# RMSNorm passes placed inside neighbouring matmul loops, in a decoder layer on eight cores

**Profile.** How to read it: one execution, slowest core, us unless ns; L and a number is a source line. 1 busy time by engine, 2 the same in 40 slices (tenths; PEclk the granted TensorE clock), 3 DMA queues, 4 the chain that set the end, 5 groups by cost and what they waited for, 6 DMA issues and landing times.

```text
span 3794.6 us, 41453 instructions; the slowest of 8 cores (3748.9 to 3794.6 us)
## 1 busy us (share of the span) xinstructions
PE 2619.3 (69%) x15255; PEld 1394.1 (37%) x15460; DVE 1270.8 (33%) x1841; ACT 543.6 (14%) x929; POOL 584.0 (15%) x329
## 2 busy tenths in 40 slices
PE   0558434555555129967988599764988988998893
PEld 0324313333333124533543445332534444444441
DVE  3133177766666332135224222122111111111113
ACT  0133011111111132110111111012100100100102
POOL 0000565555541000000000200000000000000000
PEclk9979655555555559988989599886999999999997
DMA  3772300000000034443442963634254255255242
GB/s 30 140 173 77 48 1 2 2 2 2 2 1 0 29 100 67 67 63 43 70 63 35 155 90 45 120 81 56 34 89 57 36 86 60 37 82 66 40 73 111
DMA packets 269908, 221.59 MB, mean 58 GB/s; under 512 B 37710, under 2 KB 250254, under 8 KB 264462
## 3 DMA queue, kind: packets, MB, share of 16 engines
q0 software_dynamic: 230848, 159.95, 30.7%
q1 hardware_dynamic: 38862, 58.98, 5.0%
HBM read 366.17 MB, written 13.14 MB: 100 GB/s over the span
## 4 chain that ended last, share of the span: by engine, by line
PE 62%; DVE 18%; DMA 11%; ACT 4%; issue 4%; POOL 1%; SPq 1%; DVEq 0%; ACTq 0%; POOLq 0%
PE ps L320 60%; DVE arena L326 10%; DMA arena<-w 3%; DVE arena L818 2%; ACT arena L351 2%; DVE arena L332 2%; ACT arena L336 2%; DVE arena L338 2%; PE ps L323 2%; DMA arena<-ck 2%; DMA arena<-w_in 2%; DVE arena L369 1%; POOL arena L326 1%; SPq L354 1%; DMA arena<-xp 1%
## 5 line engine op out<-in xcount | busy, mean ns | idle before, releaser
L320 PE MATMUL ps<-arena 128*128 128x512 bf16 (+6 forms) x14195 | 2502.7, 338 | 716.7 <-DVE arena L338 394.6
L320 PEld LDWEIGHTS ps<-arena 128*128 128x128 bf16 (+2 forms) x14400 | 1298.2, 106 | 1920.0 <-issue 811.5
L326 DVE TENSOR_TENSOR arena<-arena 128x512 bf16<-128x512 bf16 (+11 forms) x881 | 600.0, 697 | 725.7 <-ACT arena L351 552.8
L326 DVE TENSOR_TENSOR arena<-arena,ps 128x512 f32<-128x512 f32 (+3 forms) x288 | 178.8, 621 | 893.9 <-PE ps L320 863.1
L326 POOL TENSOR_TENSOR arena<-arena 64x1024 f32<-64x1024 f32 (+1 forms) x160 | 416.3, 2613 | 205.9 <-PE ps L320 188.6
L323 PE MATMUL ps<-arena 128*128 128x128 bf16 (+5 forms) x1060 | 120.8, 284 | 399.7 <-DVE arena L332 177.8
L323 PEld LDWEIGHTS ps<-arena 128*128 128x128 bf16 (+5 forms) x1060 | 97.1, 135 | 421.0 <-issue 418.3
L351 ACT ACTIVATE arena<-ps 128x512 bf16<-128x512 f32 (+2 forms) x224 | 107.4, 479 | 948.1 <-PE ps L320 902.2
L354 POOL DMA_DIRECT2D arena<-w x48 | 54.8, 1148 | 1153.8 <-PE ps L320 1011.5
L351 ACT ACTIVATE arena<-arena 128x2048 bf16<-128x2048 f32 (+3 forms) x122 | 124.8, 1024 | 519.6 <-DVE arena L341 230.7
L354 POOL DMA_DIRECT2D arena<-w_in x40 | 45.9, 1150 | 878.3 <-PE ps L320 701.7
(11 more groups left out here) (28 smaller groups left out, 190.9 us busy)
## 6 DMA issues: line engine op xcount, KB each, us to landing
arena<-w_in POOLq DMA_DIRECT2D x40, 1024.0 KB, 10.3
arena<-w POOLq DMA_DIRECT2D x32, 1024.0 KB, 13.0
arena<-w POOLq DMA_DIRECT2D x16, 2048.0 KB, 14.1
arena<-xm SPq DMA_DIRECT2D x18, 1024.0 KB, 5.1
arena<-xm SPq DMA_DIRECT2D x36, 256.0 KB, 3.1
y<-arena SPq DMA_DIRECT2D x9, 1024.0 KB
arena<-xp SPq DMA_DIRECT2D x8, 1024.0 KB
arena<-ck POOLq DMA_DIRECT2D x16, 512.0 KB, 10.0
```

The lines of the kernel that those rows point to most:

```text
L320: S.op('pe', lambda E: E.matmul(out, lhsT, rhs, start=start, stop=stop), reads=rd, writes=wr)
L326: S.op(eng, lambda E: E.tensor_tensor(out, a, b, op), reads=rd, writes=wr)
```

**Timings so far.**

| | us |
|---|---|
| time, median of 2 runs (3798.59 to 3802.81) | 3800.7 |
| the profiled execution's own time | 3796.1 |
| its span, slowest core (of 3748.9 to 3794.6) | 3794.6 |
| TensorE matmul busy (PE) | 2619.3 (69%) |
| TensorE weight load busy (PEld) | 1394.1 (37%) |
| VectorE busy (DVE) | 1270.8 (33%) |
| ScalarE busy (ACT) | 543.6 (14%) |
| GpSimd busy (POOL) | 584.0 (15%) |
| mean granted TensorE clock, all cores | 0.807 to 0.810 |

**Task.**

```python
def rmsnorm(x, g):
    xf = x.astype(F32)
    r = lax.rsqrt(jnp.mean(xf * xf, axis=-1, keepdims=True) + EPS)
    return (xf * r).astype(x.dtype) * g
...
# s5_mixer, after the scan
    zg = jax.nn.gelu(y)
    zg = zg * jax.nn.sigmoid(zg @ glu_w.astype(F32) + glu_b.astype(F32))
    out = zg.astype(u.dtype) @ ssm_proj
...
# decoder_layer; D = 2048
    xn = rmsnorm(x, norm1_g)
    z = xn @ w_in
    ...
    gates = jax.nn.sigmoid((z[..., o3:] + b_gate.reshape(-1)).astype(F32)).reshape(bsz, L, N_BRANCH, D)
    ...
    merged = (gates[:, :, 0] * y_pool.astype(F32) + gates[:, :, 1] * y_ssm.astype(F32)
              + gates[:, :, 2] * y_xa.astype(F32)).astype(x.dtype)
    x = x + merged @ w_out
    xn2 = rmsnorm(x, norm2_g)
    x = x + jnp.square(jax.nn.relu(xn2 @ mlp_w1)) @ mlp_w2
    return x, pool_new, hr, hi
...
    y_prompt = rmsnorm(xp, final_norm_g)
    y_sample = rmsnorm(xs, final_norm_g)
```

**Modification.** The first norm is computed in the same loop as the GLU matmuls: two or three of the 24 GLU groups follow the operations of each norm tile, and a tile's transposes come after the GLU groups of the next tile. The second norm is computed in the last column group of w_out, and the final norm in the last column group of the MLP's second matmul. The gains of the norms are loaded earlier, two small buffers become three, and some tiles lie in other regions.

```diff
@@ -933,15 +933,50 @@
 
         xnT = alloc([16, NT], BF16, R='E')
         merged = alloc([16, NT], BF16, R='D')
-        gsb = alloc([512], R='F')
+        gsbs = [alloc([512], R='F') for _ in range(3)]
         gtmp = alloc([512], R='F')
         rtmp = alloc([512], BF16, R='F')
+        gctr = [0]
+
+        def next_gsb():
+            gctr[0] += 1
+            return gsbs[gctr[0] % 3]
         use('C')
+        zg2 = alloc([8, NT], BF16)
+        glub = small['glu_b']
         m4 = mark()
         xsl = [alloc([D]) for _ in range(2)]
-        xs_b = alloc([D], BF16)
-        junk = alloc([D], BF16)
-        norm_transpose(lambda tt: I['xm'][tt * 128:(tt + 1) * 128, :], 9, xnT, 0, xsl, xs_b, junk)
+        xsb3 = [alloc([D], BF16) for _ in range(3)]
+        glu_panels = {}
+
+        def glu_unit(ui):
+            mc, gi_ = ui // 3, ui % 3
+            t0, n = TG[gi_]
+            pk = mc // 4
+            if pk not in glu_panels:
+                glu_panels[pk] = wpanel(I['glu_w'], 0, 1024, pk * 512, 512)
+            panel, prl = glu_panels[pk]
+            j = mc % 4
+            b = nb()
+            for kc in range(8):
+                mm(bank(b)[:, 0:n], panel.ap[:, kc, j * 128:(j + 1) * 128], zg.ap[:, kc, t0:t0 + n], kc == 0, kc == 7,
+                   prl + [zg.res], [PB[b]])
+            gsb = next_gsb()
+            act(gsb.ap[:, 0:n], bank(b)[:, 0:n], ACT.Sigmoid, [PB[b], glub.res], [gsb.res], bias=glub.ap[:, mc:mc + 1])
+            vtt(zg2.ap[:, mc, t0:t0 + n], gsb.ap[:, 0:n], zg.ap[:, mc, t0:t0 + n], ALU.mult, [gsb.res, zg.res], [zg2.res])
+        ui = 0
+        for k in range(9 + 1):
+            if k < 9:
+                norm_ops(I['xm'][k * 128:(k + 1) * 128, :], k, xsl, xsb3[k % 3], None)
+            for _ in range(3 if k < 6 else 2):
+                if ui < 24:
+                    glu_unit(ui)
+                    ui += 1
+            if k >= 1:
+                norm_T(xsb3[(k - 1) % 3], xnT, (k - 1) * 128)
+        while ui < 24:
+            glu_unit(ui)
+            ui += 1
         release(m4)
         bgate = small['b_gate']
 
@@ -976,13 +1012,6 @@
                         vtt(merged.ap[:, mc, t0:t0 + n], merged.ap[:, mc, t0:t0 + n], gtmp.ap[:, 0:n], ALU.add,
                             [merged.res, gtmp.res], [merged.res])
 
-        zg2 = alloc([8, NT], BF16)
-        glub = small['glu_b']
-
-        def ev_glu(mc, t0, n, b):
-            act(gsb.ap[:, 0:n], bank(b)[:, 0:n], ACT.Sigmoid, [PB[b], glub.res], [gsb.res], bias=glub.ap[:, mc:mc + 1])
-            vtt(zg2.ap[:, mc, t0:t0 + n], gsb.ap[:, 0:n], zg.ap[:, mc, t0:t0 + n], ALU.mult, [gsb.res, zg.res], [zg2.res])
-        linear_fm(I['glu_w'], 0, 1024, 0, 1024, zg, TG, ev_glu)
         gated_merge(I['ssm_proj'], 1024, zg2, 1, True)
         tap('merged1', merged.ap[:, 0, :], [merged.res], [128, NT])
         reset('C')
@@ -1140,8 +1169,14 @@
             return done()
 
         reset('E')
+        reset('B')
+        reset('F')
         x1 = alloc([9, D], R='C')
-        xr_t = [alloc([512], R='E') for _ in range(2)]
+        xn2T = alloc([16, NT], BF16, R='E')
+        xr_t = [alloc([512], R='B') for _ in range(2)]
+        rtmps = [alloc([512], BF16, R='B') for _ in range(3)]
+        xsb2 = [alloc([D], BF16, R='F') for _ in range(2)]
+        load_g('norm2_g')
         for cg in range(4):
             panel, prl = wpanel_big(I['w_out'], 0, D, cg * 512, 512)
             for tt in range(9):
@@ -1151,46 +1186,48 @@
                 for kc in range(16):
                     mm(bank(b), merged.ap[:, kc, tt * 128:(tt + 1) * 128], panel.ap[:, kc, :], kc == 0, kc == 15, [merged.res] + prl, [PB[b]])
                 vtt(x1.ap[:, tt, cg * 512:(cg + 1) * 512], bank(b), xrt.ap, ALU.add, [PB[b], xrt.res], [x1.res])
+                if cg == 3:
+                    norm_ops(Buf(x1.ap[:, tt, :], x1.res), tt, None, xsb2[tt % 2], None)
+                    if tt >= 1:
+                        norm_T(xsb2[(tt - 1) % 2], xn2T, (tt - 1) * 128)
+        norm_T(xsb2[8 % 2], xn2T, 8 * 128)
         tap('x1', x1.ap[:, 0, :], [x1.res], [128, D])
-        reset('E')
         reset('D')
+        reset('F')
         if stop <= 7:
             return done()
 
-        xn2T = alloc([16, NT], BF16, R='D')
-        xs_b = alloc([D], BF16, R='E')
-        junk = alloc([D], BF16, R='E')
-        load_g('norm2_g')
-        norm_transpose(lambda tt: Buf(x1.ap[:, tt, :], x1.res), 9, xn2T, 0, None, xs_b, junk)
-        reset('E')
-        hT = alloc([16, NT], BF16, R='E')
+        hT = alloc([16, NT], BF16, R='D')
+        junkf = alloc([D], BF16, R='F')
+        rctr = [0]
         for fq in range(4):
             def ev_h(mc, t0, n, b):
-                act(rtmp.ap[:, 0:n], bank(b)[:, 0:n], ACT.Relu, [PB[b]], [rtmp.res])
-                vtt(hT.ap[:, mc, t0:t0 + n], rtmp.ap[:, 0:n], rtmp.ap[:, 0:n], ALU.mult, [rtmp.res], [hT.res])
+                rctr[0] += 1
+                rt = rtmps[rctr[0] % 3]
+                act(rt.ap[:, 0:n], bank(b)[:, 0:n], ACT.Relu, [PB[b]], [rt.res])
+                vtt(hT.ap[:, mc, t0:t0 + n], rt.ap[:, 0:n], rt.ap[:, 0:n], ALU.mult, [rt.res], [hT.res])
             linear_fm(I['w1'], 0, D, fq * 2048, 2048, xn2T, TG, ev_h)
+            if fq == 3:
+                load_g('final_g')
             for cg in range(4):
                 panel, prl = wpanel_big(I['w2'], fq * 2048, 2048, cg * 512, 512)
                 for tt in range(9):
                     b = nb()
                     for kc in range(16):
                         mm(bank(b), hT.ap[:, kc, tt * 128:(tt + 1) * 128], panel.ap[:, kc, :], kc == 0, kc == 15, [hT.res] + prl, [PB[b]])
-                    vtt(x1.ap[:, tt, cg * 512:(cg + 1) * 512], x1.ap[:, tt, cg * 512:(cg + 1) * 512], bank(b), ALU.add, [PB[b], x1.res], [x1.res])
-        reset('D')
-        reset('E')
-        load_g('final_g')
-        yt = [alloc([D], R='D') for _ in range(2)]
-        junk = alloc([D], BF16, R='E')
-        for tt in range(9):
-            y_ = yt[tt % 2]
-            ss = ss_list[tt % 4]
-            vset(ss.ap[:, 0:1], 0.0, [ss.res])
-            act(junk.ap, x1.ap[:, tt, :], ACT.Square, [x1.res, ss.res], [junk.res, ss.res], accum_out=ss.ap[:, 0:1])
-            vts(ss.ap[:, 1:2], ss.ap[:, 0:1], 1.0 / D, EPS, ALU.mult, ALU.add, [ss.res], [ss.res])
-            act(ss.ap[:, 1:2], ss.ap[:, 1:2], ACT.Sqrt, [ss.res], [ss.res])
-            vrecip(ss.ap[:, 2:3], ss.ap[:, 1:2], [ss.res], [ss.res])
-            vstt(y_.ap, x1.ap[:, tt, :], ss.ap[:, 2:3], gbc.ap, ALU.mult, ALU.mult, [x1.res, ss.res, gbc.res], [y_.res])
-            dma('sp', O['y'][tt * 128:(tt + 1) * 128, :], y_.ap, rd=[y_.res])
+                    last = (fq == 3 and cg == 3)
+                    xres = Res() if last else x1.res
+                    vtt(x1.ap[:, tt, cg * 512:(cg + 1) * 512], x1.ap[:, tt, cg * 512:(cg + 1) * 512], bank(b), ALU.add, [PB[b], x1.res], [xres])
+                    if last:
+                        ss = ss_list[tt % 4]
+                        xt_ap = x1.ap[:, tt, :]
+                        vset(ss.ap[:, 0:1], 0.0, [ss.res])
+                        act(junkf.ap, xt_ap, ACT.Square, [xres, ss.res], [junkf.res, ss.res], accum_out=ss.ap[:, 0:1])
+                        vts(ss.ap[:, 1:2], ss.ap[:, 0:1], 1.0 / D, EPS, ALU.mult, ALU.add, [ss.res], [ss.res])
+                        act(ss.ap[:, 1:2], ss.ap[:, 1:2], ACT.Sqrt, [ss.res], [ss.res])
+                        vrecip(ss.ap[:, 2:3], ss.ap[:, 1:2], [ss.res], [ss.res])
+                        vstt(xt_ap, xt_ap, ss.ap[:, 2:3], gbc.ap, ALU.mult, ALU.mult, [xres, ss.res, gbc.res], [xres])
+                        dma('sp', O['y'][tt * 128:(tt + 1) * 128, :], xt_ap, rd=[xres])
         return done()
 
 
```

**Effect.** New time over old: 0.9766, so faster.

With the change the kernel takes 3713.3 us (median of 11 runs, the lowest 3707.4) against 3802.9 us for the kernel before (median of 10, the lowest 3796.6): a ratio of 0.9766 with a 95% interval of 0.9754 to 0.9778, 2.3% faster.

The account below looks back on a forecast made before the run. One tile at a time passing through ScalarE and VectorE while TensorE waits bounds the three changed places, TensorE the rest. Savings of 42, 25 and 26 us sum to 93, giving 3708 us; 5 us for the clock makes 3713, range 3692 to 3738.

Parts of the forecast that it names:

- The second norm: Last w_out column group with the second norm: 7 us a tile, 70 us where 113 were taken, saving 42 us.
- The final norm: Last MLP column group with the final norm: 6.2 us a tile, 32 + 58 us become 65, saving 25 us.
- The first norm: First norm, panel wait and GLU become one stage: 9.3 us a tile, 101 us against 127, saving 26 us.
- The allowance for the clock: New mixed stages: TensorE stays partly idle and on half clock there, so 5 us are added to 3708 us.
- The strongest way to be wrong: Mixed stages: half-clocked TensorE with its in-order queue alternates matmuls and norm, about 3840 us; chance of slower 0.03.
- The table load: First norm with GLU: one 1.28 us load per tile, from sigmoid back to square root, counted in its 9.3 us.

**Why the prediction was right.**

**The main cause.** The kernel got faster because the per-tile chains of the three RMSNorms stopped being exposed: while they ran, TensorE had only transposes to do, or nothing. The three stretches that hold them lost 20.0, 41.5 and 25.4 us (first, second, final norm), 87 of the 88 us by which the median core's span fell. With only one of the norms moved, its stretch lost 19.0, 41.0 and 25.7 us, and the change's small buffers and early gains alone moved the time by 0.3%, with an interval that includes no difference. Half of what the first two norms gained needed no neighbour at all: see below.

**The second norm: right, closer than its terms.** The prediction counted VectorE's work in order, 7 us a tile (a 0.69 us add, 5.5 us of chain, a 0.69 us copy), over 3.5 us of matmuls, and took 42 us off the stage. Measured: 6.65 us a tile and 41.5 us. The step is a little shorter than the sum of its parts, since on VectorE the copy, the add and the memset behind it each start 0.05 to 0.08 us before the instruction ahead of them ends. On core 4 the last column group with its norm took 68.0 us where 70 were forecast, after 112.7 before, so 44.7 us went there; 1.3 us came back ahead of the group and 1.5 us between the last copy and the first MLP panel's issue. Ahead of it the first w_out panel was waited for 20.2 us from its issue, not 17.8: the second norm's gain is now loaded beside it.

**The final norm: right.** It counted 6.2 us a tile and 25 us in all; the stores came every 6.07 us and the stretch lost 25.4 us. The chain, not the matmuls, still sets the end: TensorE was through at about 3667 us and the stores went on to 3695.

**The first norm: right in sign, mis-sized.** The prediction took 127 us for norm, wait and GLU before (77 + 12 + 38) and 101 after (87 for the mixed loop, 14 for the gate panel), 26 us less; the stage gave 20.0. On core 4, from the first Square to the first gate matmul, it was 78.3 + 12.1 + 32.5 = 122.9 us before and 90.1 + 12.8 = 102.8 after, 20.1 less. The term that was mis-sized is the GLU, counted as 38 us for 32.5. It was read to a break in TensorE's work before:

```profile
1322.31 1.91 ACT L351 ACTIVATE arena<-arena 128x2048 bf16<-128x2048 f32 x1 [10.51 <-DMA arena<-xm]
...
1412.72 36.08 PE L320 MATMUL ps<-arena 128*128 128x512 bf16 x203 [13.20 <-DMA arena<-glu_w]
...
1451.43 28.74 PE L320 MATMUL ps<-arena 128*128 128x512 bf16 x166 [2.62 <-DVE arena L326]
```

Of the 208 weight loads before that break the GLU's groups account for 24 x 8 = 192; the last 16 already belonged to the gate, whose first matmul began at 1445.2. The mixed loop, in turn, took 3 us more than counted. The first tile's GLU multiplies stand in VectorE's in-order queue for a weight panel that lands 16 us after the stage begins, a hole of 9.3 us that the sum didn't have: from the first tile's Square to the second tile's it is 17.8 us, where 9.3 were counted. The later tiles gave most of that back (9.06 us each with three GLU groups, 8.3 to 8.7 us with two, against 9.3 for all).

**The allowance for the clock: not needed.** 5 us were added because TensorE would be half idle and so at half clock in the mixed stages. The windows of core 4 (columns: stretch, its us, busy us of PE, PEld, DVE, ACT and POOL with their instructions, granted clock, DMA share, GB/s), first of the kernel after:

```profile
1336.00:1409.00 73.00, 47.36 (x314) 26.61 (x318) 34.90 (x59) 55.24 (x68) 0.00 (x0) 0.85 0.34 112
...
1428.50:1434.00 5.50, 5.08 (x16) 2.05 (x18) 0.00 (x0) 0.00 (x0) 0.00 (x0) 0.64 1.30 204
...
2477.00:2540.00 63.00, 43.40 (x266) 23.11 (x267) 34.22 (x54) 29.35 (x37) 0.00 (x0) 0.85 0.11 30
```

and of the kernel before, the second norm:

```profile
2528.00:2609.00 81.00, 16.79 (x144) 14.66 (x144) 30.37 (x45) 30.23 (x37) 0.02 (x1) 0.52 0.04 13
```

Before, the second norm ran at 0.52, next to the lower of the two levels (1.2 of 2.4 GHz); the mixed stages were granted 0.85, and TensorE mostly waited for VectorE or ScalarE in them anyway. What the clock did cost is seen at 1428.5 us, where the gated merge now begins after an idle wait, at 0.64 for 5.5 us (its first 16 matmuls took 5.1 us); before it began at full clock (16 matmuls in 3.6 us), but then stood 2.6 us for the GLU's last evictions. From its first matmul to the next stage's first load the merge took 191.6 us before and 190.5 after, on core 4. So an overestimate of 6 us in the first stage and an allowance of 5 us that was not needed cancelled, and the total came out at 89.7 us by the medians where 88 were forecast. The mechanism was right; that 3713 met 3713.3 is luck.

**The strongest way to be wrong** was that a half-clocked TensorE with an in-order queue would alternate with the norm instead of overlapping it. It didn't: the next tile's 16 matmuls lay under a tile's Square and square root, since the transposes that stand between them in TensorE's queue belong to the tile before and were due by then.

**What the prediction did not see** is how much of the gain has nothing to do with the neighbouring matmuls. With only the order changed, a tile's transposes and copies one tile late and no matmul moved, the tile fell from 8.50 to 6.15 us and the two stretches lost 19.9 and 20.7 us: all that the first norm gained and half of what the second did. Laying the second norm over w_out gave another 20.8 us. Laying the first over the GLU gave nothing on top that can be told from the spread of the cores (297.4 against 297.5 us): it hides 33 us of matmuls and a wait of 10 us for the GLU panel, but a tile grows from 6.15 to 9.06 us (1.28 us of table load and 1.88 us of multiplies in VectorE's queue, less some overlap), the first tile waits 9.3 us for the panel, and a wait for the gate panel appears at the end. That the late order alone shortened the whole run rests on these stretches and on the fastest runs (3758.7 against 3800.3 us); the interval of its ratio, 0.9651 to 1.0028, reaches 1.

**The table load.** The prediction put one load of 1.28 us per tile on the chain. With the sigmoid replaced by a ReLU, which needs none, the tile fell from 9.06 to 7.79 us and the stretch by 10.8 us: one load of the two per tile, the other being hidden under VectorE's work. The Trainium skill, page "ScalarE: Activation LUTs", section "What ACT_TABLE_LOAD costs", puts a switch at about 1.28 us for the load plus about 1.38 us of drain. The trace agrees with the load and shows no drain around either of the tile's two: removing them took 1.28 us off VectorE's wait for the square root (1.68 to 0.40), and the second load began 0.02 us after the square root had ended, with the next sigmoid 0.02 us after the load. The section "Table sets: the hidden batching unit" advises to batch calls by set; this case agrees, at 10.8 us for 16 more loads in the kernel (39 against 23).

**What to carry to other kernels.**

Where a short chain goes round several engines tile after tile, first let each tile's trip over the last engine (here transposes and copies) come one tile late: with a second bf16 buffer and no matmul moved, that gave 41 of 87 us. Lay a neighbour's matmuls over the chain after that, and price the stage by the engine with the longest in-order list per tile, adding table loads on it, panels that the first tile waits for, and prefetches that the neighbour used to hide. When a stage's end is read from a break in TensorE's work, count the matmuls first: the break may lie in the next stage.

**What the runs showed of the hardware that I had not expected.**

- A stage in which TensorE is busy for 65% of the time in short pieces (47.4 of 73 us) was granted 0.85 of the clock, and one with 69% (43.4 of 63 us) also 0.85; I had expected about half. After an idle wait the clock was 0.64 over the first 5.5 us.
- The 16 transposes of a tile took 1.87 us in the norms that stood alone, granted 0.52, and 1.05 us for most tiles of the mixed stages, granted 0.85 (others there took up to 1.87 us).
- In the four kernels that load the second norm's gain just ahead of w_out, the first w_out panel was waited for 18.0 to 19.2 us from its issue, in the four others 16.1 to 16.6 us.
- A table load of 1.28 us directly after a square root cost nothing while VectorE worked through reciprocal and scaling: with two loads a tile removed, the tile was only 1.27 us shorter.
